# A Strassen down product whose seven products run in another order

### What is the reference?

```python
def conv_ffn(h, w_up, conv_w, conv_b, w_down):
    u = h @ w_up
    up = jnp.pad(u, ((0, 0), (1, 1), (0, 0)))
    u = up[:, :-2] * conv_w[0] + up[:, 1:-1] * conv_w[1] + up[:, 2:] * conv_w[2] + conv_b
    a, b = jnp.split(u, 2, axis=-1)
    return (jax.nn.gelu(a) * b) @ w_down        # (768 x 2688) @ (2688 x 1024) in layer 0

def reference(x, c, ctx, c_ctx, ...):
    ...
    xc = ctx
    for l in range(DEPTH):                       # DEPTH = 2
        need_ctx = l < DEPTH - 1
        ...
        y, yc = mixer_ab(...) if l % 2 == 0 else mixer_c(...)
        x = post_add(x, y, mix_post_g[l], g1)
        f = conv_ffn(pre_mod(x, ffn_pre_g[l], sh2, sc2), ffn_w_up[l], ffn_conv_w[l], ffn_conv_b[l], ffn_w_down[l])
        x = post_add(x, f, ffn_post_g[l], g2)    # x + g2 * rms_norm(f)
        if need_ctx:
            ...                                  # the same for the context stream xc
    return x
```

### Which lines change?

The products run in the order 5, 4, 3, 1, 7, 2, 6. Product 4 takes the place in the second bank set that product 1 had, and product 1 accumulates on product 4 in PSUM, where before product 2 did. ScalarE therefore copies product 4 out during product 3, VectorE makes the sums from product 1 with one operation instead of two, and product 2 is added to the copy of product 4 on VectorE, where ScalarE copied the finished sum before.

```diff
--- before.py
+++ after.py
@@ -76,7 +76,7 @@
     6: (((1, 0), (0, 0), -1), ((0, 0), (0, 1), 1)),
     7: (((0, 1), (1, 1), -1), ((1, 0), (1, 1), 1)),
 }
-PRODUCT_ORDER = ((5, (0, (1,))), (1, None), (3, None), (4, None), (7, (0, (0, 1))), (2, (1, (0,))), (6, (1, (0, 1))))
+PRODUCT_ORDER = ((5, (0, (1,))), (4, None), (3, None), (1, None), (7, (0, (0, 1))), (2, (1, (0,))), (6, (1, (0, 1))))
 
 
 def fast_units():
@@ -2356,10 +2356,17 @@
 
         DTURNS = FT // 3
         FAST_BANKS = {0: (0, 1, 7), 1: (2, 3, 4)}
-        FAST_SET = {5: 0, 1: 1, 3: 0, 4: 1, 7: 0, 2: 1, 6: 0}
-        FAST_FIRST = {5: True, 1: True, 3: False, 4: True, 7: True, 2: False, 6: True}
-        OUT_M5, OUT_C12, OUT_C21 = (HALF_T * n for n in range(3))
-        C_T1, C_T, C_U1, C_11, C_U, C_GATED, C_22 = (HALF_T * n for n in range(7))
+        FAST_SET = {5: 0, 4: 1, 3: 0, 1: 1, 7: 0, 2: 1, 6: 0}
+        FAST_FIRST = {5: True, 4: True, 3: False, 1: False, 7: True, 2: True, 6: True}
+        OUT_M5, OUT_M4, OUT_C12 = (HALF_T * n for n in range(3))
+        C_T, C_U1, C_11, C_21_U, _, C_GATED, C_22 = (HALF_T * n for n in range(7))
+
+        def c_21(t):
+            return C_21_U + 2 * t + 1
+
+        def c_u(t):
+            return C_21_U + 2 * t + 2
+
         FAST_ADDS = [len(ws) == 2 and sign > 0 for _, _, _, ws, sign in FAST]
         FAST_SUBS = [len(ws) == 2 and sign < 0 for _, _, _, ws, sign in FAST]
         FAST_ADDERS = 6
@@ -2506,12 +2513,12 @@
             def bank_free(product, i):
                 if product == 5:
                     pe.wait_ge(s("taps0"), TURNS * TURN + 1)
-                elif product == 1:
+                elif product == 4:
                     pe.wait_ge(s("taps0"), TURNS * TURN + 3)
                 elif product == 3:
                     pe.wait_ge(s("fast_out"), OUT_M5 + i + 1)
-                elif product == 4:
-                    pe.wait_ge(s("fast_c"), C_T1 + i + 1)
+                elif product == 1:
+                    pe.wait_ge(s("fast_out"), OUT_M4 + i + 1)
                 elif product == 7:
                     pe.wait_ge(s("fast_out"), OUT_C12 + i + 1)
                 elif product == 2:
@@ -2569,6 +2576,8 @@
                 for t in range(HALF_T):
                     if i == end[5] + t:
                         out_of(5, t, fast_first(t))
+                    if i == end[4] + t:
+                        out_of(4, t, fast_first(HALF_T + t))
                     if i == end[3] + t:
                         out_of(3, t, fast_second(t))
                     if i == end[7] + 1 + t:
@@ -2577,8 +2586,7 @@
                     if i == end[7] + 9 + t:
                         x_square(act, "mix1", "ffnpost0", ALL_T, t)
                     if i == end[2] + t:
-                        out_of(2, t, fast_first(HALF_T + t))
-                        act.wait_ge(s("fast_out"), OUT_C21 + t + 1)
+                        act.wait_ge(s("fast_c"), c_21(t))
                         square(HALF_T + t, HALF_T + t, fast_first(HALF_T + t), 0)
             x_scaled(act, "mix1", 1)
             for t in range(HALF_T, ALL_T):
@@ -2655,12 +2663,7 @@
                         dve.wait_ge(s("fast_out"), OUT_M5 + t + 1)
                         nc.vector.tensor_tensor(fast_first(t), fast_acc(1, t), fast_first(t),
                                                 ALU.subtract).then_inc(s("fast_c"), 1)
-                    if i == end[4] + t:
-                        after_product(4)
-                        dve.wait_ge(s("fast_c"), C_T1 + t + 1)
-                        nc.vector.tensor_tensor(fast_first(t), fast_acc(4, t), fast_first(t),
-                                                ALU.add).then_inc(s("fast_c"), 1)
-                    if i == end[4] + HALF_T + t:
+                    if i == end[1] + HALF_T + t:
                         dve.wait_ge(s("fast_c"), C_T + t + 1)
                         dve.wait_ge(s("fast_out"), OUT_C12 + t + 1)
                         nc.vector.tensor_tensor(fast_second(b), fast_first(t), fast_second(t),
@@ -2680,9 +2683,12 @@
                         nc.vector.scalar_tensor_tensor(out=x[:, t, :], in0=yf[:, t, :], scalar=rms[:, t:t + 1],
                                                        in1=x[:, t, :], op0=ALU.mult,
                                                        op1=ALU.add).then_inc(s("ffnpost0_post"), 2)
-                    if i == end[2] + 1 + t:
-                        dve.wait_ge(s("fast_out"), OUT_C21 + t + 1)
-                        dve.wait_ge(s("fast_c"), C_U1 + t + 1)
+                    if i == end[2] + t:
+                        after_product(2)
+                        dve.wait_ge(s("fast_out"), OUT_M4 + t + 1)
+                        nc.vector.tensor_tensor(fast_first(b), fast_acc(2, t), fast_first(b),
+                                                ALU.add).then_inc(s("fast_c"), 1)
+                        dve.wait_ge(s("fast_c"), c_21(t))
                         nc.vector.tensor_tensor(fast_second(b), fast_second(b), fast_first(b),
                                                 ALU.subtract).then_inc(s("fast_c"), 1)
             for t in range(HALF_T):
@@ -2692,7 +2698,7 @@
             for t in range(HALF_T, ALL_T):
                 v, z = int(t >= LAT_T), zf[:, t % 2, :]
                 dve.wait_ge(used["down0"], len(FAST) - FAST_TAIL + t - HALF_T + 1)
-                dve.wait_ge(s("fast_c"), C_U + t - HALF_T + 1)
+                dve.wait_ge(s("fast_c"), c_u(t - HALF_T))
                 nc.vector.tensor_tensor(fast_second(t), fast_acc(6, t - HALF_T), fast_second(t),
                                         ALU.add).then_inc(s("fast_c"), 1)
                 dve.wait_ge(s("fast_c"), C_22 + t - HALF_T + 1)
```

### What did one profiled run look like?

How to read it: one execution, slowest core, us unless ns; L and a number is a source line. 1 busy time by engine, 2 the same in 40 slices (tenths; PEclk the granted TensorE clock), 3 DMA queues, 4 the chain that set the end, 5 groups by cost and what they waited for, 6 DMA issues and landing times.

```text
span 1526.4 us, 21692 instructions
## 1 busy us (share of the span) xinstructions
PE 1438.7 (94%) x7514; PEld 1175.2 (77%) x7514; DVE 1030.0 (67%) x1635; ACT 718.1 (47%) x1245; POOL 579.9 (38%) x519
## 2 busy tenths in 40 slices
PE   3999899999999999999999799899999999999998
PEld 1887567778888888887787587677778888888886
DVE  2368787567688668758769878798876444446445
ACT  3333666444332333234456645588775544443222
POOL 2331455343232222221335423475543444444443
PEclk9999999999999999999999899999999999999999
DMA  8230850222465346334996322010002233333331
GB/s 353 60 100 2 292 179 29 84 97 86 133 182 152 98 136 192 113 107 131 237 242 169 80 71 82 28 42 1 1 15 83 83 101 97 97 98 112 99 97 71
DMA packets 138257, 169.16 MB, mean 111 GB/s; under 512 B 8308, under 2 KB 96632, under 8 KB 137152
## 3 DMA queue, kind: packets, MB, share of 16 engines
q1 hardware_dynamic: 131488, 156.82, 32.5%
q0 software_dynamic: 6048, 11.01, 4.4%
q10 hardware_dynamic: 640, 0.26, 0.1%
HBM read 165.94 MB, written 2.14 MB: 110 GB/s over the span
## 4 chain that ended last, share of the span: by engine, by line
PE 80%; DVE 7%; ACT 4%; DMA 4%; issue 3%; POOL 2%; SPq 0%; POOLq 0%; DVEq 0%; ACTq 0%
PE ps L560 22%; PE ps L561 22%; PE ps L562 21%; PE ps L1567 4%; PE ps L1553 3%; PE ps L1578 2%; PE ps L1580 2%; DMA start_w<-in_ada_w_dram 2%; PE ps L1461 1%; DMA ada_w<-in_ada_w_dram 1%; ACT prob L1609 1%; DMA raw<-in_ffn_w_down_dram 1%; PE ps L1053 1%; POOL ssum L2603 1%; PE ps L923 1%
## 5 line engine op out<-in xcount | busy, mean ns | idle before, releaser
L552 POOL TENSOR_TENSOR w_lo<-raw,w_hi 128x1024 fp32r<-128x1024 f32 (+1 forms) x116 | 276.1, 2382 | 473.4 <-ACT w_hi L546 473.4
L560 PE MATMUL ps<-hT_hi,w_hi 128*128 128x512 f32 (+1 forms) x1096 | 387.6, 354 | 4.4 <-DVE hT_lo L2018 3.8
L561 PE MATMUL ps<-hT_lo,w_hi 128*128 128x512 f32 (+1 forms) x1096 | 385.2, 351 | 0.0
L562 PE MATMUL ps<-hT_hi,w_lo 128*128 128x512 f32 (+1 forms) x1096 | 382.8, 349 | 0.0
L560 PEld LDWEIGHTS ps<-hT_hi,w_hi 128*128 128x128 f32 x1096 | 207.4, 189 | 41.6 <-DVE hT_lo L2018 5.6
L562 PEld LDWEIGHTS ps<-hT_hi,w_lo 128*128 128x128 f32 x1096 | 206.8, 189 | 28.7
L561 PEld LDWEIGHTS ps<-hT_lo,w_hi 128*128 128x128 f32 x1096 | 207.3, 189 | 26.8
L546 ACT ACTIVATE w_hi<-raw 128x1024 fp32r<-128x1024 f32 (+1 forms) x137 | 142.3, 1041 | 97.3 <-PE ps L562 78.0
L1740 POOL TENSOR_SCALAR prob<-prob,small 128x768 f32<-128x768 f32 (+3 forms) x112 | 89.9, 804 | 120.7 <-DVE small L1658 120.7
L560 PE MATMUL ps<-w_hi,hT_hi 128*128 128x512 f32 (+1 forms) x288 | 111.8, 388 | 5.4 <-DVE hT_lo L895 2.9
L2321 DVE SCALAR_TENSOR_TENSOR conv_b<-ps,convw,conv_b 128x511 f32<-128x511 f32 (+1 forms) x63 | 39.7, 658 | 113.4 <-ACT conv_b L2264 113.4
(11 more groups left out here) (296 smaller groups left out, 2838.2 us busy)
## 6 DMA issues: line engine op xcount, KB each, us to landing
raw<-in_ffn_w_up_dram SPq DMA_DIRECT2D x84, 512.0 KB, 3.9
ada_w_up<-in_ada_w_dram SPq DMA_DIRECT2D x48, 512.0 KB, 4.1
ada_w<-in_ada_w_dram SPq DMA_DIRECT2D x32, 512.0 KB, 4.8
raw<-in_ffn_w_down_dram SPq DMA_DIRECT2D x56, 256.0 KB, 4.4
raw<-in_ffn_w_down_dram SPq DMA_DIRECT2D x21, 512.0 KB, 3.5
start_w<-in_ada_w_dram SPq DMA_DIRECT2D x8, 1024.0 KB, 8.7
raw<-in_ffn_w_down_dram POOLq DMA_DIRECT2D x31, 256.0 KB, 5.6
fast_more<-in_ffn_w_down_dram SPq DMA_DIRECT2D x28, 256.0 KB, 4.1
```

Of the source, the lines that this page charges most:

```text
L552: by.tensor_tensor(split_to(w_lo, phase, m, width), split_from(phase, m, width), split_to(w_hi, phase, m, width).bitcast(F32), ALU.subtrac ...
L560: nc.tensor.matmul(outp, s_hi, m_hi, start=first, stop=False, skip_group_check=True)
L561: nc.tensor.matmul(outp, s_hi, m_lo, start=False, stop=False, skip_group_check=True)
L562: return nc.tensor.matmul(outp, s_lo, m_hi, start=False, stop=last, skip_group_check=True)
```

### What were the times without the change?

| what | before |
|---|---|
| median of three runs | 1525.83 us |
| the profiled execution's own time | 1528.31 us |
| its span | 1526.4 us |
| TensorE matmuls, busy | 1438.7 us (94%) |
| VectorE, busy | 1030.0 us (67%) |
| ScalarE, busy | 718.1 us (47%) |
| GpSimd, busy | 579.9 us (38%) |
| the down product's matmuls (`ps<-w_hi,fg_hi`, line 560) | 216, of 400 ns |
| mean granted TensorE clock | 0.987 of full speed |

### Faster or slower?

Change in run time: +0.53%.

| | before | changed |
|---|---|---|
| median | 1524.95 us (1522.19 to 1527.94, 6 runs) | 1532.88 us (1532.40 to 1536.38, 6 runs) |
| ratio to the kernel before | | 1.0053, 95% interval 1.0040 to 1.0066 |
| the profiled execution's own time | 1528.31 us | 1536.38 us |
| its span | 1526.4 us | 1534.4 us |
| TensorE / VectorE / ScalarE / GpSimd, busy | 1438.7 / 1030.0 / 718.1 / 579.9 us | 1446.4 / 1030.3 / 718.3 / 579.1 us |

The change costs 0.53%, about 8 us. The loss lies inside the Strassen stage: 170.56 - 163.52 = 7.04 us. The changed kernel's profiled execution is 3.5 us above its median, and that of the kernel before 3.4 us above its own.

A forecast was written before the change was run, and what follows sets the result against it. The prediction took TensorE as nearly always busy in the Strassen stage, losing time to late VectorE operands. Its terms, -2.5 (middle) + 2.1 (end) + 0.4 (products 7 to 6), gave 0: 1525.8 us, range 1521.5 to 1530.5.

The forecast's parts named there:

- The way to slower that the prediction named: Border stall before product 7 returns in full, all 4.5 us, end costs 3 us: about 1529 us, 1531 with clock sag; 0.17 slower.
- What bounds the stage: Strassen stage: TensorE busy nearly throughout, about 2.05 us per nine-matmul unit, losing time where VectorE delivers a unit's operands late.
- The early stall should go.: Old unit 19's 1.70 us wait disappears with product 4 second; part of 2.5 us back from the middle's 4.47 us.
- the 2.5 us that the sum counted as won: Middle of the stage: 4.47 us of waits less 2.0 us left over gives 2.5 us back.
- VectorE should meet the gate additions with a lead.: At the four gate additions (2.77 us), VectorE is ahead, easing the 2.06 us wait; 0.5 us left for the rest.
- 1.5 us of stall: Where product 1 hands over to product 7, the subtract-to-add border reappears and leaves about 1.5 us of stall.
- About 2.1 us: End, units 68, 69 and 70: one more VectorE operation each with hand-over, 3 x 0.7 us, in front of unit 71.
- Less lead in products 7 to 6, 0.4 us.: Products 7 to 6, where VectorE is full and entered with less lead, cost perhaps 0.4 us.

### Why was the prediction wrong?

The forecast was no change, 1525.8 us within 1521.5 to 1530.5 us; the time is 1532.88 us, slower by 0.53%, above the range. The way to slower that the prediction named, a full stall before product 7 and a lower clock, with a chance of 0.17 and 1529 to 1531 us, is the nearest to what happened. In what follows units are numbered from 0; before the change units 11 to 20 were product 1 and 31 to 40 product 4, and now the two have changed places, with product 7 from unit 41 on.

**The main cause** is in two places of the stage. The second product is now one whose weights need a second, accumulating DMA, and its loads leave late, behind SyncE's wait for the end of the up stage and 16 small loads that occupy SyncE for 7.7 us; and at the end VectorE has one more operation per tile just where it sets TensorE's pace. With the small loads put behind two more units' weight loads, and product 2's sums copied out by ScalarE as before (which leaves the saved product 4 out of the result), the new order took 1526.62 us, a ratio of 1.0002 (0.9989 to 1.0014) to the kernel before, where it has 1.0053. With the loads moved alone the ratio was 1.0033, with the end put back alone 1.0036.

**What bounds the stage.** The prediction said that TensorE is busy nearly throughout and loses time where VectorE delivers late. Right: every listed wait of TensorE behind unit 2 is for VectorE's low part of the activations, 15.10 us in all against 9.65 us.

**"The early stall should go."** This is the step that failed, and with it the 2.5 us that the sum counted as won in the middle of the stage. It was argued that product 4's weights need no VectorE subtraction and no pair of small buffers, so that nothing holds their loads back. That holds, but only from the moment SyncE is free. It was busy until 704.36 us with 16 small loads that stand in front of unit 12's weight in either order. Product 1's second weight needed one landing behind them; product 4's needs two, and VectorE stood 6.71 us in front of it. A wait of 1.78 us at unit 10 took the place of the 1.70 us at unit 19. With the small loads moved behind the weights of units 12 and 13 this wait was gone. The prediction has no term for what stands in SyncE's queue.

**"VectorE should meet the gate additions with a lead."** These are four VectorE operations of the next layer's gates, 2.77 us, in VectorE's turn of unit 26. They found no lead: 1.59 us of wait remained at them, after 2.06 us. In the two kernels with the small loads moved this wait too was gone from the profiled execution. So the lead was lost in product 4, and the claim would have held had the first step done so.

**"1.5 us of stall" at the border to product 7.** The place was right and the size wrong: 3.25 us. The chain from the load's issue to VectorE takes 11.71 us, as at the old border (11.72 us). But VectorE stood idle in front of the late weight for only 1.92 us of the 3.25 us, after 4.27 us at the old border; the rest is its own work, product 1's subtractions and the gate operations of unit 38, which leave it no lead. With product 7's second weight left out the wait was 0.96 us; in three other kernels that have this border as the changed one has it, it was 2.10, 3.21 and 2.58 us. Together these three steps make 7.96 us of waits in the middle where 2.0 us were forecast and 4.47 us had been: 3.5 us lost and not 2.5 us gained. The times say so too: with the end put back alone the new order still took 1532.09 us, a ratio of 1.0036 (1.0018 to 1.0055), about 5.5 us over the kernel before.

**"About 2.1 us" at the end.** Product 2's sums are now added on VectorE, one more operation per tile in the last units. Mechanism and size of the waits were right: 1.93 us more. What was left out of the sum is that TensorE stays longer at half clock behind them, another 2.0 us in the profiled execution; the prediction had this only in its sentence on the other outcome. In the old order, with ScalarE's copies of product 2 made by VectorE and nothing else changed, the same extra operation cost 3.1 us (ratio 1.0020, interval 1.0009 to 1.0030), and its profile has 2.02 us of waits and 1.0 us of lower clock. The matmuls there start 0.43 us apart instead of 0.23 us, half clock and full clock, with nothing between. The Trainium skill ("TensorE: Matmul & The Clock Gate", section "What's actually happening") says that throttled is the default state and activity releases it, and that there are two levels; the trace agrees on the two levels.

**"Less lead in products 7 to 6, 0.4 us."** Not seen: units 64 to 66 wait 2.49 us now and 2.46 us before.

**What stays open.** The intervals of the edits made alone overlap that of the changed kernel, so how the 8 us divide between the two places is known only to a microsecond or two. The account by waits rests on one profile of each kernel, and the waits in the middle of the old order, without any edit there, were 4.47 us in one profile and 2.53 us in another. Half clock behind a wait comes and goes as well: with the end put back TensorE ran at it behind the waits at units 10 and 39 (units of 2.8 to 3.0 us), in the changed kernel's profile at neither (2.04 to 2.15 us). The border to product 7 costs the new order 2.6 us in the profile of the kernel with both edits, which is as fast as the old one; a repair of it that keeps the result was not tried.

### What carries over to other kernels?

A reordering of products is a reordering of queues: before counting on an engine that "now can run ahead", read what stands in the issuing engine's own queue at that moment, here 7.7 us of tiny loads in front of a weight with two landings. An engine that serves two operands of different units in a fixed order turns a late operand that nobody needs yet into a stall for one that is ready, so the first unit with a longer chain needs its lead before the border, not at it. Where an engine off the critical resource sets the pace at the end of a stage, an operation moved onto it costs its full duration, and TensorE's clock may charge it again.

### What did the runs show that was not expected?

- Waits of only 1.47 and 1.93 us, with three matmuls between them, came ahead of TensorE at half clock (1.2 GHz of 2.4 GHz): matmuls started 0.43 us apart instead of 0.23 us from 852.66 us on, and the granted clock from 852 to 864 us was 0.60 against 0.86 before. In the kernel before, half clock came at 852 us too, behind waits of 0.24, 1.24 and 1.24 us, but was over by 856 us and not by 862 us.
- The place of 16 loads of 4 to 6 KB each moved the time by 3 us down in one order and by 9 us up in the other. Only their place was changed, with SyncE's wait for the end of the up stage right in front of them, so it is not their bytes: it is the 7.7 us for which their issue keeps SyncE's queue, that wait, and what stands behind them.
- The chain from the issue of a 256 KB load to the use of its accumulated sum was 11.7 us at both borders, more than five units of TensorE's work. At the border to product 7 it is made of 4.21 us from the load's issue to GpSimd's, 6.84 us from there to ScalarE's rounding (0.85 us of it GpSimd's issue, and nearly all of the rest the accumulation on its way), and 0.66 us from ScalarE to VectorE.
